# The start of a two-block transformer kernel: first loads spread over four queues, router weights by rows of eight

## Chip, cores and metric

The kernel runs on one core of one Trainium2 chip. The metric is the device time of one execution in microseconds (us), as the median of several runs. All numbers are float32.

## What is computed

256 tokens of width 1024 pass through two blocks. The first block has two layers: a pooling mixer, then latent attention, each followed by a mixture of experts (32 experts, two per token). The second block has a state-space and a matrix-memory branch, cross attention to 256 memory rows and a convolutional feed-forward part. What matters here is the first layer and its router:

```python
x = x + pool_mixer(rms_norm(x, pool_norm[l]), pool_w[l], pool_b[l], pool_scale[l])
h = rms_norm(x, ffn_norm[l])
gp = softmax(h @ rg_w + rg_b)                    # group of experts
el = h @ re_w + re_b                             # expert in the group
y  = (silu(xr @ w_gate[e]) * (xr @ w_up[e])) @ w_down[e]   # for every expert's rows
mem_n = rms_norm(mem, mem_norm_g)                # keys and values of the cross attention
```

`pool_mixer` takes for each channel group the mean over a trailing window minus the token, a 256x256 product per group, adds `pool_b` and scales by `pool_scale`.

## The kernel before

Each engine has its own program, written by hand in the order in which it runs; semaphores tie them together. Weights stream through a ring of six places of 2 MB in SBUF ("slabs"): SP issues the load of a slab when PE is through with the one that held its place. The slabs come in one fixed order: the first keys of the memory (XK0), 96 slabs of the experts of layer 0 (gate, up and down for each expert), 11 of the attention, 96 of the experts of layer 1, then the second block. Three slabs of each expert layer go to spare room, among it the place of the residual X, which is parked in HBM meanwhile (`park_x`, L615, `load_over_x`, L631).

Before the first slab SP issues, in this order: the residual X (L539), seven small vectors (L546), the pooling weights `pool_w` (L549), thirteen more vectors and three small tensors of the state-space branch (L546, L552, L553), the memory rows (L561), and four loads of the router (L556 to L559). ACT issues the constants, the pooling band, `pool_b`, `pool_scale` and `ffn_gain` (L1559 to L1564).

Then layer 0 goes in a chain. ACT squares X and takes roots (`norm`, L1573, L1575). DVE scales (L1976) into XN. PE multiplies with the band (L832, L833). DVE and ACT evacuate (L1985, L1584), and PE multiplies with `pool_w` (L842). ACT norms the memory rows in the same way (`mem_norm`), and DVE takes their reciprocals (L2009). POOL scales `pool_b` (L2644), spreads a small vector (L2646) and adds the bias to both halves of X (L2651). DVE then adds the product to X in four pieces (L2015, L2016), and X is ready. PE turns X, block by block, by transposes (`turn`, L752), turns the memory rows, and forms the router's products (L869). DVE picks experts, PE sorts the tokens (L900) and forms memory keys (L797), and the experts begin (L957). Layer 1 turns X and forms the router's products in the same way.

`keep_busy` (L819) issues products whose result nobody reads, so that PE is not idle. The names `arena`, `ring` and `XN` in the rows are SBUF buffers; most small tensors, the memory rows and the pooling weights among them, lie in `arena`.

Of the kernel before, what the change touches and what calls it, by code (L numbers as in the profile page):

```python
# [25 lines left out]
P = 128  # L26
# [3 lines left out]
KD = D // P  # L30
EPS = 1e-6
# [23 lines left out]
SLOTS = T * TOP_K  # L55
# [29 lines left out]
def side_by_side(widths):  # L85
    at, cols = 0, {}
    for name, n in widths:
# [6 lines left out]
                                    ("iota", SLOTS), ("group", EXPERTS), ("causal_mask", P), ("eps", 1),  # L94
# [4 lines left out]
def constants():  # L99

    c, st = np.zeros((P, CONST_N), np.float32), np.zeros((P, STAGE_N), np.float32)

    def put(name, a):
        into, (at, n) = (c, CONST_COLS[name]) if name in CONST_COLS else (st, STAGE_COLS[name])
        into[:, at:at + n] = np.asarray(a, np.float32).reshape(-1, n)

    row, col = np.arange(P)[:, None], np.arange(P)[None, :]
    put("ident", row == col)
    put("ones", np.ones((P, P)))
    put("tri_incl", row <= col)  # L110
# [11 lines left out]
    put("eps", np.full((P, 1), EPS))  # L122
# [18 lines left out]
VECTORS = (("pool_norm", 8), ("ffn_norm", 16), ("kv_in_norm", 8), ("attn_norm", 8), ("kv_norm", 2),  # L141
# [117 lines left out]
FIRST_VECTORS = 7  # L259
# [62 lines left out]
def program(nc, a, out):  # L322
    with ExitStack() as ctx:
# [21 lines left out]
        ffn_gain = sbuf("ffn_gain", [P, 2, KD])  # L345
        PS = ctx.enter_context(nc.psum_tensor("PS", [P, 8, 512], F32))
# [23 lines left out]
        ident, ones, eps = cc("ident"), cc("ones"), cc("eps")  # L370
# [36 lines left out]
        hTf = hT[:, :, :].rearrange("p k n -> p (k n)")  # L407
        slots = hTf[:, 0:2 * TOP_K * T].rearrange("p (v n) -> p v n", v=2)
# [124 lines left out]

        block = ctx.enter_context(nc.Block())
# [3 lines left out]
        def _(sp):  # L538
            sp.dma_start(X[:, :, :], a["x"].rearrange("b (t p) d -> p (b t) d", p=P)).then_inc(s["x_loaded"], 16)  # L539

            def vectors(parts, loaded):
                for name, first, at, m in parts:
                    src = a[name]
                    dims = " ".join(f"a{i}" for i in range(len(src.shape)))
                    src = src.rearrange(f"{dims} -> ({dims})").rearrange("(r p) -> r p", p=P)
                    sp.dma_start(vec_rows[at % P:at % P + m, at // P, :], src[first:first + m, :]).then_inc(s[loaded], 16)  # L546

            vectors(VEC_PARTS[:FIRST_VECTORS], "vec_loaded")
            sp.dma_start(pool_w, a["pool_w"].rearrange("a g (c p) d -> p (a g c) d", p=P)).then_inc(s["pool_loaded"], 16)  # L549
            vectors(VEC_PARTS[FIRST_VECTORS:], "vec2_loaded")  # L550
            for at, name in ((0, "s5_lam_re_2"), (S5J, "s5_lam_im_2")):
                sp.dma_start(s5_rows[at:at + S5J, :], a[name][0].rearrange("(j g) p -> j (g p)", g=2)).then_inc(s["s5_loaded"], 16)  # L552
            sp.dma_start(ldt2[32:32 + S5J, :], a["s5_log_dt_2"][0].rearrange("(j g) -> j g", g=2)).then_inc(s["s5_loaded"], 16)  # L553

            def router_loads(layer):
                sp.dma_start(rw[:, :, 0:GROUPS], a["router_group_w"][layer].rearrange("(k p) g -> p k g", p=P)).then_inc(s["row_loaded"], 16)  # L556
                sp.dma_start(rw[:, :, GROUPS:], a["router_expert_w"][layer].rearrange("(k p) g -> p k g", p=P)).then_inc(s["row_loaded"], 16)
                sp.dma_start(rb[:, 0:GROUPS], a["router_group_b"][layer].partition_broadcast(P)).then_inc(s["row_loaded"], 16)
                sp.dma_start(rb[:, GROUPS:], a["router_expert_b"][layer].partition_broadcast(P)).then_inc(s["row_loaded"], 16)  # L559

            sp.dma_start(memt, a["mem_2"].rearrange("b (t p) d -> p (b t) d", p=P)).then_inc(s["mem_loaded"], 16)  # L561
            router_loads(0)

            sp.wait_ge(s["vec2_loaded"], 16 * (len(VEC_PARTS) - FIRST_VECTORS))
            sp.wait_ge(s["pool_loaded"], 16 * 3)

            def loads_ahead():

                router_loads(1)
# [16 lines left out]
            def experts(layer, n0):  # L586
# [30 lines left out]
                def load_over_x():  # L617

                    name = ("ffn0", "ffn1")[layer]
                    sp.wait_ge(s["x_loaded"], 16 * (2 + 2 * layer))  # L620
# [116 lines left out]
        def _(pe):  # L737
# [8 lines left out]
            def turn(v, bank=4):  # L746
# [73 lines left out]

            pe.wait_ge(s["const_loaded"], 16)
            keep_busy(7, 8)
# [23 lines left out]
            def moe(layer, name, n0):  # L846
# [9 lines left out]
                turn(X)  # L856
# [14 lines left out]
                if layer == 0:  # L871
                    pe.wait_ge(s["vec2_loaded"], 16 * (len(VEC_PARTS) - FIRST_VECTORS))
# [4 lines left out]
                    pe.wait_ge(s["s5_loaded"], 16 * 3)  # L877
# [363 lines left out]
            def mix():  # L1241
                pe.wait_ge(s["s5_loaded"], 16 * 12)
# [307 lines left out]
        def _(act):  # L1550
# [7 lines left out]

            act.dma_start(const[:, :], a["const"]).then_inc(s["const_loaded"], 16)  # L1559
            act.dma_start(band, a["inverse_counts"]).then_inc(s["band_loaded"], 16)  # L1560
            act.dma_start(pool_b, a["pool_b"].rearrange("a g d -> (a g d)").partition_broadcast(P)).then_inc(s["pool_loaded"], 16)
            act.dma_start(pool_scale, a["pool_scale"][0].partition_broadcast(P)).then_inc(s["pool_loaded"], 16)

            act.dma_start(ffn_gain[:, :, :], a["ffn_norm"].rearrange("l (p k) -> p l k", p=P)).then_inc(s["gain_loaded"], 16)  # L1564

            def norm(name, src=X, ready=None, each=1):
# [3 lines left out]
                for t in range(TT):  # L1570
# [4 lines left out]
                    act.activation(rms[:, t:t + 1], ssq[:, t:t + 1], ACT.Sqrt, bias=eps, scale=1.0 / D).then_inc(s["norm_rms"], 1)  # L1575

# [39 lines left out]
            act.wait_ge(s["x_loaded"], 16)  # L1616
            act.wait_ge(s["const_loaded"], 16)
            norm("pool")
# [21 lines left out]
            def moe(layer, name, n0):  # L1640
# [4 lines left out]
                hT_upper(name, ["ffn_norm"], KD * layer)  # L1645
# [20 lines left out]
                act.wait_ge(s["gain_loaded"], 16)  # L1666
# [289 lines left out]
        def _(dve):  # L1956
# [20 lines left out]

            def hT_lower(name, gains, at=0, dsts=(hT,), bank=4, col=vec):
# [19 lines left out]
            dve.wait_ge(s["x_loaded"], 16)  # L1998
# [4 lines left out]

            norm("pool")
# [16 lines left out]
            def moe(layer, name, n0):  # L2021
# [3 lines left out]
                hT_lower(name, ["ffn_norm"], KD * layer)  # L2025
# [95 lines left out]
                dve.wait_ge(s["gain_loaded"], 16)  # L2121
# [21 lines left out]
                def experts(windows):  # L2143
# [70 lines left out]
                    dve.wait_ge(s["x_loaded"], 16 * (3 + 2 * layer))  # L2214
# [419 lines left out]
        def _(pool):  # L2634
# [75 lines left out]
            def s5_tables():  # L2710
# [23 lines left out]
                pool.wait_ge(s["s5_loaded"], 16 * 5)  # L2734
# [54 lines left out]
```

## Time and profile before

| | |
|---|---|
| median of 3 runs | 1687.35 us (1687.29 to 1689.33) |
| the profiled execution | 1685.24 us |
| its span, first to last instruction | 1683.5 us |
| PE busy | 1598.2 us, 95% |
| DVE, ACT, POOL busy | 456.9, 234.3, 96.7 us |
| DMA | 512.46 MB, mean 304 GB/s over the span |
| granted clock of PE | 1.00 in all 40 slices |
| chain that ended last | PE 62%, DMA 31%, DVE 4% |

A row's time is counted from the start of the span. The profiled execution takes 1.7 us more than its span, for what lies around it. DMA issues are no busy time of an engine; in the timeline they stand as SPq and ACTq, with the time that the issuing engine's queue was held. The time "to landing" runs from the issue to the arrival of all bytes.

### The profile page before, as it was taken

The page shows a single profiled execution, that of the slowest core. Times are in us where ns is not written, and L with a number is a line of the kernel's source. Part 1 is how long each engine was busy: PE and PEld are TensorE (multiplying, and loading weights), DVE is VectorE, ACT ScalarE, POOL GpSimd, SP SyncE. Part 2 cuts the span into 40 slices and gives each one's busy share as a digit, 9 for nine tenths or more (in the row PEclk, how much of TensorE's full clock was granted, in tenths as well). Part 3 has the DMA queues.
Part 4 walks back from the last instruction along what each step waited for, and adds up shares of the span by engine and source line. Part 5 has one row for each costly group of instructions (what it writes and reads, how often), then busy time and mean ns, then how long its engine had stood idle before and what let it go on. Part 6 is the DMA issues. An engine that isn't in the chain of part 4 may idle for free.

```text
span 1683.5 us, 21965 instructions
## 1 busy us (share of the span) xinstructions
PE 1598.2 (95%) x9007; PEld 994.0 (59%) x9007; DVE 456.9 (27%) x985; ACT 234.3 (14%) x519; POOL 96.7 (6%) x165
## 2 busy tenths in 40 slices
PE   7999998898989999999998888989999999999998
PEld 7755544444445765755544444447568857788843
DVE  4311111111112332312211111114986411344411
ACT  4110000000002131101000000003122212200000
POOL 2300000000000000009400000000000000000000
PEclk9999999999999999999999999999999999999999
DMA  9999999999998734799999999999332453444400
GB/s 319 417 424 424 426 426 426 426 426 426 427 424 301 246 122 177 292 405 423 428 426 427 425 426 426 427 423 364 117 117 100 150 200 100 163 150 150 150 25 25
DMA packets 107943, 512.46 MB, mean 304 GB/s; under 512 B 17034, under 2 KB 46315, under 8 KB 74091
## 3 DMA queue, kind: packets, MB, share of 16 engines
q1 hardware_dynamic: 105595, 506.24, 75.0%
q10 hardware_dynamic: 2288, 5.40, 0.9%
q8 instruction: 40, 0.66, 0.2%
q14 instruction: 20, 0.16, 0.0%
HBM read 506.38 MB, written 5.24 MB: 304 GB/s over the span
## 4 chain that ended last, share of the span: by engine, by line
PE 62%; DMA 31%; DVE 4%; SPq 1%; issue 1%; ACT 0%; POOL 0%; DVEq 0%; ACTq 0%; POOLq 0%
DMA ring<-in_w_up 30%; PE PS L957 14%; PE PS L1514 9%; PE PS L1001 5%; PE PS L1225 5%; PE PS L1526 4%; PE PS L986 3%; PE PS L900 2%; PE PS L1433 2%; PE PS L1204 2%; PE PS L812 2%; PE PS L1475 2%; PE PS L1408 2%; PE PS L797 1%; PE PS L1417 1%; DMA ring<-in_x_wkv 1%
## 5 line engine op out<-in xcount | busy, mean ns | idle before, releaser
L957 PE MATMUL PS<-ring,arena 128*64 128x256 f32 x3968 | 449.2, 381 | 55.6 <-DMA ring<-in_w_up 43.6
L957 PEld LDWEIGHTS PS<-ring,arena 128*64 128x64 f32 x3968 | 287.6, 137 | 237.5 <-DMA ring<-in_w_up 60.9
L1001 PE MATMUL PS<-ring,arena 128*64 128x512 f32 x992 | 226.5, 598 | 1.2 <-ACT arena L1693 1.2
L2170 DVE TENSOR_TENSOR arena<-PS,arena 128x256 f32<-128x256 f32 x64 | 27.2, 425 | 720.5 <-ACT arena L1685 720.5
L1001 PEld LDWEIGHTS PS<-ring,arena 128*64 128x64 f32 x992 | 66.2, 136 | 152.9 <-issue 152.9
L1514 PE MATMUL PS<-hT,ring 128*128 128x256 f32 x640 | 138.3, 379 | 0.0
L1514 PEld LDWEIGHTS PS<-hT,ring 128*128 128x128 f32 x640 | 121.6, 190 | 16.5
L986 PE MATMUL PS<-arena,hT 64*128 64x512 f32 x512 | 127.2, 615 | 1.2 <-ACT arena L1702 1.2
L1693 ACT ACTIVATE arena<-PS 128x256 f32<-128x256 f32 x64 | 24.6, 384 | 508.4 <-PE PS L973 508.4
L1225 PE MATMUL PS<-hT,ring 128*128 128x256 f32 x384 | 85.8, 384 | 0.0
L1702 ACT ACTIVATE arena<-PS 128x512 f32<-128x512 f32 x64 | 38.2, 597 | 306.2 <-PE PS L1001 306.2
L1225 PEld LDWEIGHTS PS<-hT,ring 128*128 128x128 f32 x384 | 73.6, 193 | 11.2 <-issue 1.2
L1526 PE MATMUL PS<-ring,arena 128*128 128x512 f32 x176 | 75.7, 592 | 0.0
L986 PEld LDWEIGHTS PS<-arena,hT 64*128 64x128 f32 x512 | 44.1, 186 | 39.9 <-issue 30.2
L1526 PEld LDWEIGHTS PS<-ring,arena 128*128 128x128 f32 x176 | 33.4, 190 | 41.7 <-issue 41.4
L2182 DVE SCALAR_TENSOR_TENSOR hT<-hT,arena 128x512 f32<-128x512 f32 x64 | 50.5, 789 | 0.4 <-PE PS L986 0.2
L2353 DVE TENSOR_SCALAR arena<-PS,VT 128x256 f32<-128x256 f32 x48 | 23.0, 537 | 77.5 <-PE PS L1514 77.4
L2358 DVE SCALAR_TENSOR_TENSOR arena<-PS,VT,arena 128x255 f32<-128x255 f32 (+2 forms) x104 | 43.5, 476 | 1.1
L2164 DVE COPY arena<-arena 128x512 f32 (+1 forms) x64 | 28.7, 448 | 29.4 <-issue 22.2
L973 PEld LDWEIGHTS PS<-const,arena 128*128 128x128 f32 x128 | 20.3, 206 | 24.8 <-issue 24.7
L900 PE MATMUL PS<-arena,XN 128*128 128x256 f32 x128 | 32.3, 409 | 0.9 <-DVE arena L2095 0.9
L900 PEld LDWEIGHTS PS<-arena,XN 128*128 128x128 f32 x128 | 31.2, 335 | 3.2 <-issue 2.9
(434 smaller groups left out, 1417.3 us busy)
## 6 DMA issues: line engine op xcount, KB each, us to landing
ring<-in_w_gate SPq DMA_DIRECT2D x62, 2048.0 KB, 25.5
ring<-in_w_up SPq DMA_DIRECT2D x62, 2048.0 KB, 25.6
ring<-in_w_down SPq DMA_DIRECT2D x62, 2048.0 KB, 24.6
ring<-in_f_w_up SPq DMA_DIRECT2D x22, 1024.0 KB, 6.6
ring<-in_w_in SPq DMA_DIRECT2D x9, 2048.0 KB, 18.8
ring<-in_f_w_down SPq DMA_DIRECT2D x5, 2048.0 KB, 8.0
arena<-in_w_gate SPq DMA_DIRECT2D x2, 2048.0 KB, 23.9
ring<-in_x_wkv SPq DMA_DIRECT2D x2, 2048.0 KB, 8.4
```

Source lines behind the costliest of these rows:

```text
L812: mm = pe.matmul(PS[:, 1, :], hT[:, k, t * P:(t + 1) * P], w[:, k, :], start=(k == 0), stop=(k == KD - 1))
L900: mm = pe.matmul(PS[:, 4 * half + c // 2, c % 2 * T:(c % 2 + 1) * T], XN_rows[:, t, c, :], sel[:, t, half * T:(half + 1) * T], start=(t == ...
L957: mm = pe.matmul(PS[half * WINDOW:(half + 1) * WINDOW, bank, m * half_f:(m + 1) * half_f], xw[bank][:, k, :], mat(k, F_EXP)[:, half * half ...
L986: mm = pe.matmul(PS[:, 4 + 2 * t + half, :], buf[rows, t * P:(t + 1) * P], y2[rows, :], start=first, stop=last, skip_group_check=True)
L1001: mm = pe.matmul(PS[half * WINDOW:(half + 1) * WINDOW, 3, :], hidT[:, w, k * WINDOW:(k + 1) * WINDOW], mat(k, D)[:, half * 512:(half + 1) ...
L1204: mm = pe.matmul(PS[:, 2 + 2 * half + t, :], oT[:, h, t * P:(t + 1) * P], w[:, h, :], start=(h == 0), stop=(h == HEADS - 1))
L1225: mm = pe.matmul(PS[:, bank + b, f % 2 * T:(f % 2 + 1) * T], w[:, k, f * P:(f + 1) * P], x[:, k, :], start=(k == 0), stop=(k == kx - 1))
L1514: mm = pe.matmul(PS[:, 2 * (j % 2) + h, f * T:(f + 1) * T], w[:, k, h, f * P:(f + 1) * P], x[:, k, :], start=(k == 0), stop=(k == KD - 1))
L1526: mm = pe.matmul(PS[:, 4 + 2 * t + half, :], gF[:, c, t * P:(t + 1) * P], w[:, c - 4 * j, half * 512:(half + 1) * 512], start=(c == 0), st ...
L1702: act.activation(y2, PS[:, 3, :], ACT.Copy).then_inc(g["y_sbuf"], 1)
L2182: dve.scalar_tensor_tensor(gates2, slots[:, 0, :], slot_of[:, w, bass.ds(linear(e, 1, 0), 1)], slots[:, 1, :], ALU.is_equal, ALU.mult).the ...
L2358: ins = dve.scalar_tensor_tensor(v, ps(f)[:, 0:T - back], taps[f][back], v, ALU.mult, ALU.add)
```

## The change

- X is loaded in two halves, one by SP and one by ACT, each first in its queue.
- ACT issues, behind the constants, the four loads of the router, and at its end the memory rows. SP keeps six vectors and `pool_w`; behind them it waits for the three tensors of the pooling and issues the slabs.
- POOL issues the remaining 13 vectors and the three small tensors. Its bias add waits for all of them, as before.
- The router's weights are loaded so that partition p holds rows 8p to 8p+7 (`"(p k) g"` in place of `"(k p) g"`), in both layers. To match, `turn` reads X with a step of 8 columns (`X_rows`), and the gain is read from `ffn_gain`, which has that order. `ffn_norm` leaves the small vectors.
- The constant eps is set by DVE, not loaded. PE's first products, 20 in place of 8, read a tile set by DVE and no longer wait for the constants.
- On DVE the norm of X comes ahead of the copy of the small vectors.

```diff
         def _(sp):
-            sp.dma_start(X[:, :, :], a["x"].rearrange("b (t p) d -> p (b t) d", p=P)).then_inc(s["x_loaded"], 16)
...
+            sp.dma_start(X[:, 0, :], a["x"].rearrange("b (t p) d -> p (b t) d", p=P)[:, 0, :]).then_inc(s["x_loaded"], 16)
+            vectors(sp, VEC_PARTS[:FIRST_VECTORS], "vec_loaded")
             sp.dma_start(pool_w, a["pool_w"].rearrange("a g (c p) d -> p (a g c) d", p=P)).then_inc(s["pool_loaded"], 16)
...
-            sp.wait_ge(s["vec2_loaded"], 16 * (len(VEC_PARTS) - FIRST_VECTORS))
             sp.wait_ge(s["pool_loaded"], 16 * 3)
...
+        def router_loads(eng, layer):
+            eng.dma_start(rw[:, :, 0:GROUPS], a["router_group_w"][layer].rearrange("(p k) g -> p k g", p=P)).then_inc(s["row_loaded"], 16)
+            eng.dma_start(rw[:, :, GROUPS:], a["router_expert_w"][layer].rearrange("(p k) g -> p k g", p=P)).then_inc(s["row_loaded"], 16)
+            eng.dma_start(rb[:, 0:GROUPS], a["router_group_b"][layer].partition_broadcast(P)).then_inc(s["row_loaded"], 16)
+            eng.dma_start(rb[:, GROUPS:], a["router_expert_b"][layer].partition_broadcast(P)).then_inc(s["row_loaded"], 16)
...
-                            mm = pe.transpose(PS[:, bank + j, at:at + P], v[:, t, c * P:(c + 1) * P], ident)
+                            part = v[:, t, c * P:(c + 1) * P] if rows is None else rows[:, t, c, :]
+                            mm = pe.transpose(PS[:, bank + j, at:at + P], part, ident)
...
+            pe.wait_ge(s["dve_step"], 2)
+            for _ in range(20):
+                pe.matmul(PS[:, 7, 0:P], warm, warm, start=True, stop=True)
             pe.wait_ge(s["const_loaded"], 16)
-            keep_busy(7, 8)
...
+            act.dma_start(X[:, 1, :], a["x"].rearrange("b (t p) d -> p (b t) d", p=P)[:, 1, :]).then_inc(s["x_loaded"], 16)
             act.dma_start(const[:, :], a["const"]).then_inc(s["const_loaded"], 16)
+            router_loads(act, 0)
             act.dma_start(band, a["inverse_counts"]).then_inc(s["band_loaded"], 16)
...
+            act.dma_start(memt, a["mem_2"].rearrange("b (t p) d -> p (b t) d", p=P)).then_inc(s["mem_loaded"], 16)
...
+            vectors(pool, VEC_PARTS[FIRST_VECTORS:], "vec2_loaded")
+            for at, name in ((0, "s5_lam_re_2"), (S5J, "s5_lam_im_2")):
+                pool.dma_start(s5_rows[at:at + S5J, :], a[name][0].rearrange("(j g) p -> j (g p)", g=2)).then_inc(s["vec2_loaded"], 16)
+            pool.dma_start(ldt2[32:32 + S5J, :], a["s5_log_dt_2"][0].rearrange("(j g) -> j g", g=2)).then_inc(s["vec2_loaded"], 16)
             pool.wait_ge(s["pool_loaded"], 16 * 3)
             step(pool.tensor_tensor(pool_b, pool_b, pool_scale, ALU.mult))
-            pool.wait_ge(s["s5_loaded"], 16 * 3)
+            pool.wait_ge(s["vec2_loaded"], 16 * SECOND_LOADS)
```

ACT's program at its start, before: five loads, then the table load and the first norm of X.

```order
L1559 DMA const<-in_const 128x1193
L1560 DMA arena<-in_inverse_counts 128x1536
L1561 DMA arena<-in_pool_b 128x1024
L1562 DMA arena<-in_pool_scale 128x1024
L1564 DMA ffn_gain<-in_ffn_norm 128x2x8
L1569 ACT_TABLE_LOAD
L1569 ACTIVATE stat<-const 1x1
L1573 ACTIVATE XN,stat<-X 128x1024
```

The same place now:

```order
L1555 DMA X<-in_x 128x1024
L1556 DMA const<-in_const 128x1192
L545 DMA arena<-in_router_group_w 128x8x4
L546 DMA arena<-in_router_expert_w 128x8x32
L547 DMA arena<-in_router_group_b 128x4
L548 DMA arena<-in_router_expert_b 128x32
L1558 DMA arena<-in_inverse_counts 128x1536
L1559 DMA arena<-in_pool_b 128x1024
L1560 DMA arena<-in_pool_scale 128x1024
L1561 DMA arena<-in_mem 128x2x1024
L1563 DMA ffn_gain<-in_ffn_norm 128x2x8
L1568 ACT_TABLE_LOAD
```

Eleven loads now stand ahead of the table load and the norm, six more than before; the band and the pooling tensors come behind the four of the router.

POOL's program at its start, before (the last of these rows adds the bias to X):

```order
L2633 UNCONDITIONAL_BRANCH
L2644 ISA
L2644 TENSOR_TENSOR arena<-arena 128x1024
L2646 COPY arena<-arena 16x128
L2651 TENSOR_TENSOR X<-X,arena 128x1024 x2
```

And now, from the twelfth of its sixteen loads on:

```order
L542 DMA arena<-in_f_conv_w 5x128
L542 DMA arena<-in_f_conv_b 44x128
L2652 DMA arena<-in_s_lam_re 16x128
L2652 DMA arena<-in_s_lam_im 16x128
L2653 DMA arena<-in_s_log_dt 16x2
L2655 ISA
L2655 TENSOR_TENSOR arena<-arena 128x1024
L2657 COPY arena<-arena 16x128
L2662 TENSOR_TENSOR X<-X,arena 128x1024 x2
```

POOL had nothing ahead of its first operation but the wait for the pooling tensors; it now issues sixteen loads first.

## Rows read from the trace of the kernel before

**Rows 1.** Chain of waits, whole span; columns: start us, us, what

```profile
19.65 4.68 POOL X L2651 x2
29.82 3.71 PE PS L752 x32
46.29 8.02 PE PS L900 x32
54.30 4.32 PE PS L797 x20
58.62 7.06 PE PS L957 x64
...
209.62 23.31 DMA ring<-in_w_up
```

**Rows 2.** Timeline, PE, ACT and DVE, 6 to 30 us; start, duration, instruction, [idle before]

```profile
6.41 3.78 PE L819 MATMUL PS<-const 128*128 128x128 f32 x16 [6.41 <-DMA const<-in_const]
11.30 1.83 PE L819 MATMUL PS<-const 128*128 128x128 f32 x14
13.60 0.70 PE L832 MATMUL PS<-arena,XN 128*128 128x256 f32 x2 [0.47 <-DVE XN L1976]
...
6.43 1.28 ACT L1569 ACT_TABLE_LOAD   x1 [6.43 <-DMA const<-in_const]
8.92 1.04 ACT L1573 ACTIVATE XN<-X 128x1024 f32<-128x1024 f32 x1
19.14 0.84 ACT L1584 ACTIVATE arena<-PS,VT 128x256 f32<-128x256 f32 x2 [0.41 <-PE PS L833]
21.31 0.20 ACT L1569 ACTIVATE stat<-const 1x1 f32<-1x1 f32 x1 [1.33 <-DMA arena<-in_mem]
23.95 0.30 ACT L1575 ACTIVATE stat<-stat,const 128x1 f32<-128x1 f32 x1
...
29.07 0.69 DVE L2016 TENSOR_TENSOR X<-X,arena 128x512 f32<-128x512 f32 x1
```

**Rows 3.** Timeline, DMA issues by SP, 4 to 23 us

```profile
4.42 2.42 SPq L546 DMA_DIRECT2D arena<-in_mix_norm_g  x1
...
14.08 0.41 SPq L553 DMA_DIRECT2D arena<-in_s_log_dt  x1
...
15.00 0.47 SPq L556 DMA_DIRECT2D arena<-in_router_group_w  x1
...
15.52 1.44 SPq L557 DMA_DIRECT2D arena<-in_router_expert_w  x1
...
17.00 3.93 SPq L558 DMA_DIRECT2D arena<-in_router_group_b  x1
...
20.97 0.43 SPq L559 DMA_DIRECT2D arena<-in_router_expert_b  x1
...
21.51 1.24 SPq L580 DMA_DIRECT2D ring<-in_x_wkv  x1
```

**Rows 4.** Timeline, DMA issues by ACT, 0 to 4 us (first and last of five)

```profile
0.75 0.45 ACTq L1559 DMA_DIRECT2D const<-in_const  x1
...
2.94 0.63 ACTq L1564 DMA_DIRECT2D ffn_gain<-in_ffn_norm  x1
```

**Rows 5.** Timeline, DMA issues by SP, 545 to 553 us (router of layer 1)

```profile
545.91 3.79 SPq L557 DMA_DIRECT2D arena<-in_router_expert_w  x1
549.75 3.15 SPq L558 DMA_DIRECT2D arena<-in_router_group_b  x1
```

**Rows 6.** Windows: stretch, us, busy of PE, PEld, DVE, ACT, POOL, PEclk, DMA, GB/s

```profile
20.00:22.00 2.00, 2.00 (x11) 1.74 (x10) 0.00 (x0) 0.69 (x2) 2.00 (x2) 1.00 0.37 54
```

**Rows 7.** Loads issued at 99.96, 580.35 and 727.50 us; KB, us to landing

```profile
ring<-in_w_gate SPq DMA_DIRECT2D x1, 2048.0 KB, 9.4
...
ring<-in_w_gate SPq DMA_DIRECT2D x1, 2048.0 KB, 7.8
...
ring<-in_w_gate SPq DMA_DIRECT2D x1, 2048.0 KB, 8.0
```

More of the change, by code:

```diff
@@ L368, in bc @@
             return v.to_broadcast([P, *shape])
-        ident, ones, eps = cc("ident"), cc("ones"), cc("eps")
+        ident, ones, eps = cc("ident"), cc("ones"), eps_at[:, 0:1]
         ssq, rms, rinv = stat[:, 0:2], stat[:, 2:4], stat[:, 4:6]
@@ L532, in program, with vectors @@
         gain2 = ar(7680, D)
+        def vectors(eng, parts, loaded):
+            for name, first, at, m in parts:
+                src = a[name]
+                dims = " ".join(f"a{i}" for i in range(len(src.shape)))
+                src = src.rearrange(f"{dims} -> ({dims})").rearrange("(r p) -> r p", p=P)
+                eng.dma_start(vec_rows[at % P:at % P + m, at // P, :], src[first:first + m, :]).then_inc(s[loaded], 16)
+        def router_loads(eng, layer):
[3 more added lines that the diff above has]
+            eng.dma_start(rb[:, GROUPS:], a["router_expert_b"][layer].partition_broadcast(P)).then_inc(s["row_loaded"], 16)
         block = ctx.enter_context(nc.Block())
@@ L538, in _ @@
         def _(sp):
-            sp.dma_start(X[:, :, :], a["x"].rearrange("b (t p) d -> p (b t) d", p=P)).then_inc(s["x_loaded"], 16)
[L541 to L546, printed above, removed]
@@ L555, in router_loads @@
[L555 to L559, printed above, removed]
@@ L744, in slab_wait, with turn @@
                     pe.wait_ge(loaded(n), slab_bytes_due(n))
-            def turn(v, bank=4):
+            def turn(v, bank=4, rows=None):
                 for j in range(KD // 2):
@@ L855, in moe @@
                 pe.wait_ge(s["x_ready"], MOE_X[layer])
-                turn(X)
+                turn(X, rows=X_rows)
                 if layer == 0:
@@ L1575, in norm, with router_gain @@
                     act.activation(rms[:, t:t + 1], ssq[:, t:t + 1], ACT.Sqrt, bias=eps, scale=1.0 / D).then_inc(s["norm_rms"], 1)
+            def router_gain(layer):
+                return lambda name, c: ffn_gain[:, layer, c:c + 1]
             def hT_upper(name, gains, at=0, dsts=(hT,), bank=4, col=vec):
@@ L1614, in norm_halves @@
                             half(t)
-            act.wait_ge(s["x_loaded"], 16)
+            act.wait_ge(s["dve_step"], 2)
+            act.wait_ge(s["x_loaded"], 32)
+            norm("pool")
             act.wait_ge(s["const_loaded"], 16)
-            norm("pool")
             act.wait_ge(s["vec_ready"], 1)
@@ L1644, in moe @@
                     act.wait_ge(s["hm_moved"], 2)
-                hT_upper(name, ["ffn_norm"], KD * layer)
+                act.wait_ge(s["gain_loaded"], 16)
+                hT_upper(name, ["ffn_norm"], col=router_gain(layer))
                 if layer:
@@ L1976, in norm, with router_gain @@
                         dve.tensor_scalar(XN[:, t, :], src[:, t, :], rinv[:, t:t + 1], None, ALU.mult).then_inc(s["norm_xn"], 1)
+            def router_gain(layer):
+                return lambda name, c: ffn_gain[:, layer, c:c + 1]
             def hT_lower(name, gains, at=0, dsts=(hT,), bank=4, col=vec):
@@ L1996, in scale_turned @@
                        .then_inc(s["h_scaled"], 1)
-            dve.wait_ge(s["x_loaded"], 16)
+            step(dve.memset(eps, EPS))
+            step(dve.memset(warm, 1.0))
+            dve.wait_ge(s["x_loaded"], 32)
+            norm("pool")
             dve.wait_ge(s["vec_turned"], 1)
@@ L2024, in moe @@
                     dve.wait_ge(s["hm_moved"], 2)
-                hT_lower(name, ["ffn_norm"], KD * layer)
+                dve.wait_ge(s["gain_loaded"], 16)
+                hT_lower(name, ["ffn_norm"], col=router_gain(layer))
                 norm(name)
```

34 lines of the change are left out of this document (13 added, 21 removed).

## The prediction

> **What bounds the kernel now.** I read the chain of waits first, for what the prologue is worth; then the timeline of the first 60 us, engine by engine; then the windows and the landings of the slabs, to see whether an earlier transfer or an earlier release of a place counts. The chain [rows 1] runs through POOL's bias add at 19.65, PE's turn of X at 29.82, the sort at 46.29 and the first expert at 58.62. From there PE is the chain until 209.62; then the waits for slabs take over to the end of layer 0. So the experts start under PE and end under the DMA, and the same happens in layer 1.
>
> The reader should see two things in the rest. First, X is ready at 29.76 [rows 2], by DVE's last addition, and two waits end together before it: POOL's bias adds end at 24.33 [rows 1], and ACT's norm of the memory rows, which began at 21.31 [rows 2] when those rows had landed, ends at 24.25 [rows 2]. DVE's four pairs of additions then take 5.4 us. Second, SP was busy issuing until 21.4 and issued the first slab at 21.51 [rows 3]; from 20 to 22 us the DMA engines were busy for 0.37 of the time, at 54 GB/s [rows 6]. That hole is what an earlier first slab would fill.
>
> But the hole is not on the path for long. A 2 MB load into a quiet queue lands after 7.8 us, and the load issued at 99.96, when PE freed a place, landed after 9.4 [rows 7]. So at 100 us the stream of slabs is only 9.4 - 7.8 = **1.6 us** behind PE's releases. If all slabs come earlier by more than that, SP waits for a place, and PE decides. In layer 1 the load issued at 727.50 took 8.0 us [rows 7]: there the slack is 0.2 us already. What counts is therefore when PE gets to the experts.
>
> **The change, part by part.** Durations are of the profiled execution (1685.24 us, its span of 1683.5 and 1.7 around it), which lies 2.1 us under the median of 1687.35; differences are carried over to the median.
>
> *ACT's issues.* The norm of X now stands behind eleven loads. The five old ones took from 0.75 to 3.57 [rows 4], 2.82 us. Half of X and the memory rows are plain loads at 0.49 each with the gap. The router's four took 0.47, 1.44, 3.93 and 0.43 on SP [rows 3], and in layer 1 the two in the middle 3.79 and 3.15 [rows 5]. The second of them had much queued ahead of it in both places; on ACT there are only half of X and the constants, so I take 0.45 for it. The third came behind two loads of 1024 pieces each, as it does here, so I keep 3.93. With gaps the four take 5.44. ACT is free at 0.75 + 2.82 + 0.98 + 5.44 = 10.0 us. The ends: 6.5 if each of the four costs 0.45, and 13.3 with 3.79 for the second. The table load of 1.28, which lay under the wait for X at 6.43 [rows 2], now comes after it: the first square starts at 11.4 in place of 8.92 [rows 2], **2.5 us later**; with the ends, 1.0 earlier to 5.8 later. X itself lands earlier, and that is hidden.
>
> *The chain to X.* From that square to the end of ACT's evacuation at 19.98 [rows 2] each step waits for the one before: ACT's roots, DVE's scaling, PE's band products from 13.60, DVE and ACT. It moves by 2.5 as a whole, to 22.5. The band, fourth from the end of ACT's list, is issued at about 7 us and wanted at 16. The memory rows have landed by then (before, ACT stood idle for 1.33 us for them [rows 2]), so the norm of the memory rows starts at 22.5 in place of 21.31: X is ready **1.2 us later**. PE's product with `pool_w` ends at 28.5, before DVE's last pair needs it.
>
> *POOL.* Its sixteen loads are the same tensors as the stretch of SP's list from 4.42 to 14.49 [rows 3], 0.63 us each. No row shows a load issued by POOL. Between the shortest issue there, 0.41, and the longest, 3.93 [rows 3], I take the mean, 0.63: POOL is through at 10.5 and then waits for the pooling tensors. ACT issues those by 8.9, and I expect them at about 15. Scaling `pool_b` takes 2.35, like one of the bias adds [rows 1], the small copy 0.4 with its gaps, and the bias adds start at about 17.8. They may start as late as 19.65 + 1.2 = 20.85 before they count, so a load may cost up to (20.85 - 0.4 - 2.75) / 16 = 1.1 us. Cost here: nothing, hidden under ACT's chain.
>
> The Trainium skill, "SBUF — State Buffer", section "SBUF: two separate sides", speaks against this queue: GpSimd writes the descriptors of its own loads and is locked out while VectorE runs an operation in a two-port mode; a load of about 620 ns took 3100 there. By an estimate with that figure for all sixteen, POOL would be through at 50 us, and X ready some 35 us later; with 620 ns nothing changes. No row here can show which; DVE has next to nothing to run in the first 11 us.
>
> *PE's early products.* They start on DVE's tile at about 1 us. The first sixteen records of L819 took 3.78 us, 236 ns each, and fourteen later ones 1.83, 131 each [rows 2]: PE starts at half pace, as at 1.2 GHz in place of 2.4, though the granted clock reads 1.00. Forty records and the seven products behind the vectors keep it active to about 10 us; then it idles until 16. If the pace falls again, the band products cost up to 3.78 - 1.88 = 1.9 us more. I take 0, since before the slow stretch PE had never run at all, and keep 1.9 as the end.
>
> *The turn of X.* X is now read with a step of 8. The sort reads its operand that way already: 8.02 us for 32 records, 250 ns, against 4.32 for 20, 216 ns, for the keys right behind it [rows 1]. I take the difference, 34 ns, for each of the 16 transposes: **0.5 us**. The ends are 0, hidden under the transposes' own 116 ns (3.71 for 32 [rows 1]), and 16 x (250 - 116) = 2.1. It stands on the chain in both layers.
>
> *Slabs.* SP now issues seven loads and waits for the pooling tensors, so the first slab goes out at about 15 in place of 21.51 [rows 3], 6.5 earlier. Cover for the memory rows and the vectors is ample. eps, the constants' one column less and the gain from another tile cost nothing.
>
> *Sum.* Experts of layer 0 start 1.2 + 0.5 = 1.7 later. The end of layer 0 moves by 1.7 - 1.6 = +0.1, since the slabs' earlier start allows the full 1.6. Layer 1 adds 0.5 - 0.2 = +0.3. In all **+0.4**: 1685.6 for the profiled execution, **1687.8** as the median.
>
> **The rivals.**
>
> *The issues are cheap.* If the new order of the router's rows lets ACT issue freely, the square starts 1.0 earlier and the evacuation ends at 19.0. With memory rows and bias in time, X is ready 2.3 earlier. Then layer 0 gains 2.3 - 0.5 + 1.6 = 3.4, which the slabs allow (first one due by 18.1), layer 1 loses 0.3: 3.1 less, **1684.3**. With a free turn it is 1683.4. For it: with the new order a partition reads one run of HBM in place of eight. Against: the pieces in SBUF stay as small, and both layers' rows show long issues.
>
> *POOL becomes the bound (slower).* If each of its loads costs more than 1.1 us, the bias adds come late, and all of the chain behind them. At 1.5 they start at 0.4 + 24 + 2.75 = 27.2 in place of 19.65 [rows 1]: X 7.5 later, layer 0 +7.5 + 0.5 - 1.6 = 6.4, in all +6.7, **1694.1**. For it: POOL had no loads in this kernel, so its price is open. Against: only the sum of sixteen counts, and it has 17.7 us.
>
> *The slabs start no earlier.* Band, `pool_b` and `pool_scale` stand behind the router's loads on ACT, and SP waits for them. If that wait ends at 21.5 as before, the move does nothing for the slabs, and POOL's bias starts at 21.5 + 2.75 = 24.25: 4.6 later. Layer 0 +4.6 + 0.5 - 1.6 = 3.5, in all +3.8, **1691.2**. For it: the longest issues of the list stand right ahead of these tensors. Against: less of the traffic competes with them.
>
> **How the numbers follow.** Forecast 0.38, cheap issues 0.32, POOL 0.14, late pooling tensors 0.16. A measurement can tell about 0.2%, 3.4 us, from no change. Cheap issues reach that only with most of the turn hidden: 0.14 faster. POOL's case brings 0.13 slower, the late tensors 0.09, the upper ends of the forecast 0.01: 0.23 slower. The same: 0.63. The range goes from 1683.4, the best of the cheap case, to 1692.0, above the late tensors and the forecast with ACT at 13.3; it leaves out most of POOL's case and some of the ends, under 0.2.
>
> **What would show it.** ACT's table load at 10 us, after an issue of 3 to 4 us, shows the first step; the norm of the memory rows right after ACT's evacuation, with no wait, the second; POOL's bias adds ahead of DVE's first addition, the third. Transposes of X above 116 ns show the turn, a first slab at 15 us the slabs, and a load near 100 us that lands after 7.8 to 8 us, that PE decides. An X that is ready before 29 or after 33 us makes the prediction wrong, and so does an end of layer 0 that follows the first slab.

## The result, and the profile after

The changed kernel takes **1694.26 us** as the median of six runs (1692.72 to 1698.39), against 1687.32 for the kernel before in the same session. The ratio is 1.0047, with a 95% interval of 1.0037 to 1.0057: slower by 7 us, and outside my range of 1683.4 to 1692.0. The profiled execution took 1693.57 us, its span is 1691.4, 7.9 longer than before.

I read the prologue first. Timeline of ACT, changed kernel, 0 to 25 us (start us, us, instruction, [idle before]); the ACTq rows are DMA issues:

```profile
2.35 1.80 ACTq L546 DMA_DIRECT2D arena<-in_router_expert_w  x1
4.19 3.61 ACTq L547 DMA_DIRECT2D arena<-in_router_group_b  x1
...
10.74 0.57 ACTq L1563 DMA_DIRECT2D ffn_gain<-in_ffn_norm  x1
11.40 1.28 ACT L1568 ACT_TABLE_LOAD   x1 [11.40 <-issue]
...
12.81 1.04 ACT L1572 ACTIVATE XN<-X 128x1024 f32<-128x1024 f32 x1
...
23.97 0.84 ACT L1586 ACTIVATE arena<-PS,VT 128x256 f32<-128x256 f32 x2 [0.39 <-PE PS L830]
24.70 0.19 ACT L1568 ACTIVATE stat<-eps_at 1x1 f32<-1x1 f32 x1
```

ACT issued until 11.31 us. The first square starts at 12.81 in place of 8.92 [rows 2], 3.9 later, though both halves of X had landed by 6 us (4.8 and 5.2 us after their issues at 0.75 and 0.76). The norm of the memory rows starts at 24.70, right after the evacuation, with no wait: that step stands as forecast, only later.

The same stretch on PE; L829 and L830 are the band products, L747 turns X:

```profile
9.23 1.83 PE L814 MATMUL PS<-const 128*128 128x128 f32 x14
16.67 1.22 PE L829 MATMUL PS<-arena,XN 128*128 128x256 f32 x2 [5.61 <-DVE XN L1979]
...
18.11 1.06 PE L829 MATMUL PS<-arena,XN 128*128 128x256 f32 x2
...
20.49 0.60 PE L829 MATMUL PS<-arena,XN 128*128 128x256 f32 x2
...
23.77 7.07 PE L839 MATMUL PS<-arena 128*128 128x256 f32 x32
30.68 3.06 PE L814 MATMUL PS<-const 128*128 128x128 f32 x26
33.58 1.92 PE L747 MATMUL PS<-const,X 128*128 128x128 f32 x16
...
41.38 4.65 PE L792 MATMUL PS<-arena,ring 128*128 128x256 f32 x14
```

After 5.61 us of idle the first three pairs of band products (256 columns) take 1.04 to 1.22 us, later ones 0.60: half pace. The window of 10 to 20 us has a granted clock of 0.67, that is 1.2 GHz for part of it. From the first band product to L839 it takes 7.10 us, 5.34 before. The strided turn of X takes 1.92 us for 16 records, 1.97 before: nothing lost there. The keys at 41.38, behind 32 records of the router's products, are slow again (the keys at 46.90 take 3.27 us for as many records).

DVE's last addition, POOL and the first slab of the changed kernel, same view:

```profile
32.44 0.69 DVE L2023 TENSOR_TENSOR X<-X,arena 128x512 f32<-128x512 f32 x1
...
9.19 0.48 POOL L2653 DMA_DIRECT2D arena<-in_s_log_dt  x1
18.10 2.34 POOL L2655 TENSOR_TENSOR arena<-arena 128x1024 f32<-128x1024 f32 x1 [8.43 <-DMA arena<-in_pool_scale]
...
20.87 4.67 POOL L2662 TENSOR_TENSOR X<-X,arena 128x1024 f32<-128x1024 f32 x2
...
18.05 0.39 SPq L574 DMA_DIRECT2D ring<-in_x_wkv  x1
```

X is ready at 33.13 in place of 29.76. POOL's sixteen loads were through at 9.67, its bias adds at 25.54, ahead of DVE's first addition at 27.73. The first slab went out at 18.05, 3.5 earlier than before, and that brought little: in the chain of waits the first expert comes 4.36 later than at 58.62 [rows 1], and the last expert of layer 0 3.42 later. Before:

```profile
498.61 3.67 PE PS L957 x32
```

and in the changed kernel:

```profile
62.98 7.30 PE PS L953 x63
...
502.03 3.67 PE PS L953 x32
```

The other 4.5 us of span lie behind layer 0, in places that the change doesn't touch or where it costs nothing (the strided turn of layer 1 takes 1.95 us, the plain one 1.91). PE, last group of attention, before:

```profile
627.97 2.05 PE L1187 MATMUL PS<-arena 128*128 128x128 f32 x16 [1.11 <-ACT arena L1762]
```

and in the changed kernel, with the keys behind the router's products of layer 1:

```profile
631.67 3.48 PE L1183 MATMUL PS<-arena 128*128 128x128 f32 x16 [1.11 <-ACT arena L1765]
...
668.64 3.66 PE L866 MATMUL PS<-arena,hT 128*128 128x36 f32 x32
672.13 5.38 PE L792 MATMUL PS<-arena,ring 128*128 128x256 f32 x16
```

The same instructions behind the same idle of 1.11 us ran at full pace in one execution and at half pace in the other (+1.4 us). The keys lost the pace behind 3.5 us of products 36 columns wide, with no idle at all (3.70 us for the 16 records before).

### The profile page after: what moved, and what is told of

It reads as the page before. It is cut to its first block, busy times and chain, and to the rows that moved or that the text cites. A ratio compares the mean times of both kernels' runs of the same rounds, so it can differ in the third digit from the quotient of the medians.

```text
span 1691.4 us, 22014 instructions
## 1 busy us (share of the span) xinstructions
PE 1609.3 (95%) x9031; PEld 1005.0 (59%) x9031; DVE 457.5 (27%) x987; ACT 234.2 (14%) x519; POOL 105.8 (6%) x181
## 4 chain that ended last, share of the span: by engine, by line
PE 64%; DMA 30%; DVE 4%; SPq 1%; ACTq 1%; ACT 1%; issue 0%; DVEq 0%
DMA ring<-in_w_up 29%; PE PS L953 15%; PE PS L1510 9%; PE PS L997 5%; PE PS L1221 5%; PE PS L1522 4%; PE PS L982 2%; PE PS L896 2%; PE PS L1429 2%; PE PS L1200 2%; PE PS L807 2%; PE PS L1404 2%; PE PS L1471 2%; PE PS L792 1%; DMA ring<-in_x_wkv 1%; PE PS L1413 1%
## 5 line engine op out<-in xcount | busy, mean ns | idle before, releaser
L792 PE MATMUL PS<-arena,ring 128*128 128x256 f32 x128 | 32.8, 411 | 1.6 <-DMA ring<-in_x_wkv 1.6
```

The source lines that it names most:

```text
L792: mm = pe.matmul(PS[:, bank, col + i * T:col + (i + 1) * T], w[:, k, f * P:(f + 1) * P], x[:, k, :], start=(k == 0), stop=(k == KD - 1), s ...
```

## The experiments

Twelve runs: both kernels again, and ten that differ from one of them in a stated edit. Each is timed against the kernel before in its own session (median there 1687.34 to 1687.39). Behind a median stands the ratio to it, with its 95% interval in brackets.

**1. Both kernels once more.** No edit.

> The changed kernel once more, for a second profile: of its 7.9 us of longer span some 3.4 lie in the first MoE stage and the rest in stretches of half pace on PE and in one landing, at 632 us, 672 us, and 1145 to 1180 us. Theory A (these stretches follow from where PE's idle time falls, and so repeat when the timing repeats): 1692.5 to 1695, and a granted clock below 1.00 in the same four windows, 10 to 20, 624 to 636, 664 to 696 and 1157 to 1188 us. Theory B (they come by chance): the first window again, the later ones elsewhere or not at all, and a span 1 to 4 us away from 1691.4.

> The kernel before once more, for a second profile; its first lies 2.1 us under the median of its runs. Theory A (stretches of half pace in the later stages come and go from one execution to the next, in this kernel too): the stretch up to the experts of layer 0 stays (58.6), and one or more of the windows 620 to 640, 664 to 696, 1130 to 1157 and 1157 to 1190 show another granted clock than in the first profile (1.00, 1.00, 1.00, 0.95), with the span moved by 1 to 3 us. Theory C (only a later start brings them): the four clocks as in the first profile, span 1683 to 1684.

The changed kernel: 1693.0 us, 1.0041 [1.0028, 1.0054], profiled span 1689.2. The kernel before: one execution, span 1686.3, against 1683.5. Windows, first profile of before (us, busy time of PE, PEld, DVE, ACT, POOL, then the granted clock, DMA share, GB/s):

```profile
620.00:640.00 20.00, 17.56 (x72) 10.23 (x71) 2.00 (x3) 6.25 (x14) 1.89 (x1) 1.00 0.61 236
...
1157.00:1190.00 33.00, 33.00 (x177) 28.01 (x177) 22.65 (x42) 6.07 (x8) 0.00 (x0) 0.95 0.86 311
```

The second profile of before:

```profile
620.00:640.00 20.00, 17.56 (x67) 11.07 (x66) 2.00 (x3) 5.28 (x13) 1.89 (x1) 0.91 0.61 236
...
1157.00:1190.00 33.00, 33.00 (x162) 28.01 (x162) 20.05 (x36) 5.59 (x7) 0.00 (x0) 0.84 0.77 280
```

The changed kernel, first and then second profile:

```profile
620.00:640.00 20.00, 17.56 (x70) 11.13 (x69) 4.61 (x6) 6.26 (x14) 1.14 (x1) 0.91 0.58 229
```

```profile
10.00:20.00 10.00, 5.38 (x24) 4.65 (x23) 2.82 (x7) 4.15 (x8) 1.82 (x1) 0.67 1.04 354
620.00:640.00 20.00, 17.56 (x74) 10.31 (x73) 3.39 (x5) 6.26 (x14) 1.90 (x1) 1.00 0.60 236
```

The keys behind the router, in the first profile of before:

```profile
37.45 3.29 PE L797 MATMUL PS<-arena,ring 128*128 128x256 f32 x14
```

and in the second, with the last expert of layer 0 (at 498.61 in the first):

```profile
36.70 4.98 PE L797 MATMUL PS<-arena,ring 128*128 128x256 f32 x14
...
497.70 3.67 PE PS L957 x32
```

So the half pace at 10 to 20 us belongs to the change (1.00 in both profiles of before); that at 620 to 640 comes and goes in both kernels, and so does that of the keys behind the router. The kernel before, with its experts at 58.62 and 58.65, differed by 0.91 us at the end of layer 0 and by 2.8 us of span between two executions. My single profile of before was a lucky one, 2.1 us under its median, and part of the 4.5 us is that.

**2. PE kept busy up to the band products.**

```diff
-            keep_busy(7, 7)
+            keep_busy(7, 28)
```

> 28 in place of 7 products of constants behind the turn of the first vectors, so that PE has no idle from 11.1 to 16.7 us. Theory A (the 5.6 us of idle cost the pace of the band products): these run at full pace from the start, 0.6 us for a pair of records in place of 1.1, ACT's evacuation ends at 22.9 in place of 24.8, X is ready 1.9 us earlier and the time is 1691.5 to 1693. Rival (the half pace has another source, the landing of slabs or the weights' reads): the first band products take 1.1 us again and the time stays at 1694.3.

1689.32 us, 1.0016 [1.0007, 1.0025]: 3.7 to 4.9 us less than the changed kernel by products that nobody reads, and 2 us less than I expected. On PE:

```profile
9.15 6.52 PE L814 MATMUL PS<-const 128*128 128x128 f32 x56
16.46 0.70 PE L829 MATMUL PS<-arena,XN 128*128 128x256 f32 x2 [0.80 <-DVE XN L1979]
...
39.24 3.29 PE L792 MATMUL PS<-arena,ring 128*128 128x256 f32 x14
```

The band products start 0.2 earlier and run at full pace; X is ready at 31.47. The keys behind the router kept the pace too; that this is the fill's doing is not shown, since they are slow or not in either kernel. The experts start at 60.42, 2.3 to 2.6 earlier than in the changed kernel, and the rest came in the later stretches, where its cause is open. This is the change with its pace kept: +1.8 us at the experts, +1.9 at the end.

The profiles of all the kernels agree on the band products. In nine PE had been idle for at most 0.87 us ahead of them, and they took 5.4 to 5.5 us; in the other five, behind 3.07 to 5.61 us of idle, 7.1 to 8.5 us.

**3. A later start alone.** In the kernel before, and in the kernel of experiment 2:

```diff
-                    keep_busy(7, 13)
+                    keep_busy(7, 31)
```

> The kernel before, with 31 in place of 13 products of constants ahead of the first turn of X: PE turns X at about 33.0 in place of 29.8 us, without an idle, and the experts start at about 61.8, near where the changed kernel starts them (62.7 and 63.0). Theory A (a later start is carried to the end in full, since the slabs leave no slack, and the half pace of the later stages is a thing of its own): before + 3.2, 1690.6, with the windows of layer 1 at the granted clock of before. Theory B (the slabs give 1.6 us back, as I forecast): 1689.0. Theory C (the later start itself brings the half pace between 620 and 700 us and the late landing at 1155): 1692.5 to 1695, with clock and landing as in the changed kernel.

> The changed kernel with PE filled up to the band products (28 in place of 7 products), which took 4 to 5 us off it, and 18 more products ahead of the first turn of X, so that the experts start at about 62.6, as late as in the changed kernel, but with no half pace before them. Theory A (the start is carried, the later stretches are separate): the filled kernel's 1689.3 + 2.2 = 1691.5. Theory C (the late start brings the later stretches with it): 1693 to 1695, near the changed kernel's 1693 to 1694.3.

1691.33 us (1.0026 [1.0016, 1.0037]) and 1693.06 us (1.0035 [1.0024, 1.0047]). The first moved the experts by 2.8 and the end by 3.9. In the second they start at 64.5, 2 us later than I meant, so it went 5.9 and the end 5.7; that its time lies in theory C's range says nothing, then. Theory A is the nearest, within 1.1 us: a later start is carried to the end. Its other half did not hold: the granted clock of the first was 0.95 in 664 to 696 us and 0.90 in 1157 to 1190, against 1.00 and 0.95 before. The slabs gave back 0.5 in the first (layer 0 ends 2.34 later), not 1.6. The late landing at 1155, which theory C wanted, came in neither.

**4. The old order of the router's rows,** with plain turns and the gain from the turned vectors (the first diff line stands for both loads):

```diff
-  rearrange("(p k) g -> p k g", p=P)
+  rearrange("(k p) g -> p k g", p=P)
-                turn(X, rows=X_rows)
+                turn(X)
```

> The router's rows in their old order of features (eight runs per partition), X turned by contiguous columns and the gain from the turned vectors again, in both layers; the queues as changed. Theory A (the strided turn costs nothing; it took 1.92 us for 16 records where the plain one took 1.97): no change from the changed kernel beyond 1 us, 1693 to 1695.5, and ACT's second and third load of the router again at 1.8 and 3.6 us. Rival (the turn and the new order cost 0.5 us in each layer, as I forecast): 1693.3 or less, with the turn itself shorter; or the old order makes ACT's issues longer, by up to 2 us, and the time goes to 1696.

1693.76 us, 1.0033 [1.0020, 1.0047]: no difference from the changed kernel (1693.0 and 1694.26). ACT's second and third loads of the router took 1.86 and 3.28 us, so their new order is not what makes them long or short. The strided turn costs nothing that shows.

**5. The router's loads elsewhere.** On SP behind `pool_w`, or on ACT behind the first norm of X:

```diff
-            router_loads(act, 0)
+            router_loads(sp, 0)
```

```diff
             norm("pool")
+            router_loads(act, 0)
```

> The router's four loads of layer 0 go back to SP, behind pool_w; all else as changed. Theory A (ACT's issues of 11.3 us hold the first square): ACT is through with its issues at about 4.8 us, the first square starts at about 6.2 when X has landed, PE goes from its warm products to the band products with hardly an idle, so at full pace; the memory rows or POOL's bias adds end last, and X is ready at 25.5 to 28 in place of 33.1. The experts of layer 0 start 5 to 7 us earlier than in the changed kernel: 1685 to 1689. Rival (the loss lies elsewhere, in POOL's queue, the strided turn or later stages): X is ready earlier, but the time stays within 2 us of 1694.3.

> The router's four loads of layer 0 stay on ACT, but behind the first norm of X, at about 10 us; seven loads stand ahead of the norm. With the loads on SP behind pool_w the square started at 7.2, but pool_w landed only at 19.7, POOL waited for it, and nothing was gained. Theory A (the order of the loads decides: the router's small pieces kept pool_w and the slabs back): square at about 7, pool_w and the pooling tensors land by 14, POOL's bias adds run 17 to 21.7, PE goes from band products to pool_w's product with under 1 us of idle, X is ready at 26.5 to 28.5, and the experts start 5 to 6 us earlier than in the changed kernel: 1684 to 1687.5, less than before. Rival (ACT's long issues now hold its own evacuation, due at 15.4): the issues take 6.5 us or more and end after 17, X is ready at 29 to 31, 1687 to 1690.

1695.49 us (1.0052 [1.0038, 1.0066]) and 1693.73 us (1.0041 [1.0029, 1.0053]): both misses. The square did start at 7.2 and 7.3, and the band products ran at full pace at 11.1, but X was ready at 32.6 in both: PE waited about 3 us for `pool_w`, and the product with it ran at 8.86 us in place of 7.07. SP and POOL with the loads on SP:

```profile
5.53 10.17 SPq L546 DMA_DIRECT2D arena<-in_router_expert_w  x1
...
19.74 2.35 POOL L2655 TENSOR_TENSOR arena<-arena 128x1024 f32<-128x1024 f32 x1 [9.92 <-DMA arena<-in_pool_w]
```

ACT's issues with the loads behind the norm, and its evacuation:

```profile
11.36 7.62 ACTq L547 DMA_DIRECT2D arena<-in_router_group_b  x1
19.02 1.54 ACTq L548 DMA_DIRECT2D arena<-in_router_expert_b  x1
20.69 1.57 ACT L1585 ACTIVATE arena<-PS,VT 128x256 f32<-128x256 f32 x4 [10.58 <-issue]
```

and the landing of `pool_w` and `pool_scale` there (KB, us from issue to landing):

```profile
arena<-in_pool_w SPq DMA_DIRECT2D x1, 1024.0 KB, 16.0
...
arena<-in_pool_scale ACTq DMA_DIRECT2D x1, 512.0 KB, 11.6
```

In the changed kernel `pool_w`, issued at 3.59 as here, landed after 9.3 us, and it was `pool_scale`, issued late by ACT, that POOL waited for. When ACT issued freely, `pool_w` landed at 19.6, and POOL waited for that: the one wait took the other's place. That ACT's large loads take `pool_w`'s share of the transfer engines is my reading; no run changes them alone. The longest issue among the router's loads was 3.61 us early in ACT's list, 7.62 later, 10.17 on SP.

**6. The vectors on POOL alone,** in the kernel before: the moves of the sixteen loads, and nothing else of the change.

```diff
-            vectors(VEC_PARTS[FIRST_VECTORS:], "vec2_loaded")
+            vectors(pool, VEC_PARTS[FIRST_VECTORS:], "vec2_loaded")
```

> The kernel before with one part of the change alone: the small vectors and the three loads of the s5 parameters go by POOL's queue; SP keeps X, the first vectors, pool_w, the memory rows and the router's rows ahead of the slabs. Theory A (POOL's sixteen loads cost nothing; SP is about 10 us earlier with memory rows and router): the loads take 0.5 us each on POOL, the first slab goes out near 13 to 16 in place of 21.5, but POOL still waits for pool_w, which the router's pieces may hold back as in the run before (landed 19.7 there): X is ready between 29 and 33, so 1686.5 to 1691. Rival (POOL's queue is what costs): POOL's loads end after 17 us, its bias adds come late and X is ready after 33: over 1691.

1688.51 us, 1.0006 [0.9997, 1.0014]: no difference that the runs can tell. POOL's loads took 0.5 us each and cost nothing; SP then spent the time on the router's loads (5.56 us for one), so the first slab went out at 20.15, not at 13 to 16.

**7. Fewer pieces.** The router's weights land as one run per partition in a tile of their own, and DVE copies them into place.

```diff
-            router_loads(act, 0)
+            router_rows(act)      # "(p k) g -> p (k g)"
+            dve.tensor_copy(rw[:, :, GROUPS:], rw_in[:, KD * GROUPS:] ...)
```

> As changed, but the router's rows of layer 0 land as one run per partition in a tile of their own, and DVE copies them into place: 256 pieces in place of 2048, the same order of queues. Theory A (ACT's issues were long for the number of pieces): the four loads take 0.4 to 0.7 us each in place of 0.64, 1.80, 3.61 and 0.45, ACT is through at about 7 us, the first square starts at about 8.2 in place of 12.8. But all of ACT's large loads then go out sooner and share the transfer engines with pool_w, whose pieces are 1 KB: it lands at 18 to 20, POOL's bias adds end at 26 to 27 and X is ready at 31.5 to 32.6, with PE idle before pool_w's product and at half pace in it: 1690.5 to 1693.5. Rival (the issues are long for another reason, the state of the queue): the third load again takes 3 us or more, nothing changes.

In a second kernel 12 products of constants follow the band products:

```diff
+            keep_busy(3, 12)
             pe.wait_ge(s["pool_loaded"], 16 * 3)
```

> The kernel with the staged rows, and 12 products of constants between the band products and the wait for pool_w, so that PE isn't idle there. Theory A (half pace after an idle adds its own 2 to 3 us): pool_w's product runs at full pace (7.07 us for 32 records), the keys behind the router's products too (3.3 us for 14), and the time is 1.5 to 3 us under that with the staged rows alone. Rival (PE is not on the chain there, POOL is): the same time within 1 us.

1695.98 us (1.0051 [1.0038, 1.0064]) and 1691.76 us (1.0030 [1.0020, 1.0040]). Both lie outside what I expected. The cause of the long issues is shown, in the first:

```profile
2.16 0.82 ACTq L549 DMA_DIRECT2D mtmp<-in_router_expert_w  x1
3.01 0.50 ACTq L550 DMA_DIRECT2D arena<-in_router_group_b  x1
...
20.64 2.36 POOL L2667 TENSOR_TENSOR arena<-arena 128x1024 f32<-128x1024 f32 x1 [10.97 <-DMA arena<-in_pool_scale]
```

With 256 pieces in place of 2048 the second and third loads take 0.82 and 0.50 us. But POOL now waits until 20.64 for `pool_scale` (I had expected `pool_w`), and X is ready at 33.51: here a transfer is what POOL waits for, no longer an issue. The fill was a miss as I put it. The idle lay ahead of the band products, which waited for the band, so the half pace stayed there, and the fill delayed `pool_w`'s product to 25.43 and X to 34.41. Its median is still 4 us less, and not by the theory I gave: the first kernel stood 1.63 us inside its first expert with no wait that the profile shows, as both kernels of experiment 5 did (1.65 and 1.78). Why is open.

**8. An order by due time.** Staged rows; ACT issues X, constants, band, pooling tensors and gain, norms X, and only then issues the router's rows and the memory rows; POOL no longer waits for `pool_w`.

```diff
             norm("pool")
+            router_rows(act)
+            act.dma_start(memt, ...)
-            pool.wait_ge(s["pool_loaded"], 16 * 3)
+            pool.wait_ge(s["pool_loaded"], 16 * 2)
```

> An order by due time: staged rows; ACT issues half of X, constants, band, pool_b, pool_scale and gain, loads its table, takes the first norm, and only then issues the router's four loads and the memory rows; pool_w counts on a semaphore of its own kind, so that POOL waits for pool_b and pool_scale alone; 6 products of constants ahead of pool_w's product. Theory A (what each transfer waits behind decides): the first square starts at about 6, pool_scale lands at 14 to 15, POOL's bias adds end at 22, the memory rows land at 18 to 19.5, X is ready at 27 to 28.5 in place of 29.8 before, and the experts start 1.5 to 2.5 us earlier than before: 1684.5 to 1686.5. Rival (the traffic of the first 20 us is the bound whatever the order): X is ready at 30 to 32, 1687.5 to 1690.

1688.12 us, 1.0002 [0.9994, 1.0011] (one of twelve executions took 7248 us and is not in the ratio). On ACT, DVE and POOL:

```profile
5.84 1.04 ACT L1580 ACTIVATE XN<-X 128x1024 f32<-128x1024 f32 x1
...
20.02 0.20 ACT L1576 ACTIVATE stat<-eps_at 1x1 f32<-1x1 f32 x1 [2.62 <-DMA arena<-in_mem]
...
7.64 0.75 DVE L1990 TENSOR_SCALAR XN<-X,stat 128x1024 f32<-128x1024 f32 x1
...
7.69 0.80 POOL L542 DMA_DIRECT2D arena<-in_f_conv_b  x1
...
14.16 2.35 POOL L2669 TENSOR_TENSOR arena<-arena 128x1024 f32<-128x1024 f32 x1 [3.94 <-DMA arena<-in_pool_scale]
```

X is ready at 28.46, 1.3 before the kernel before; now the memory rows decide. X came as theory A had it (27 to 28.5); the time did not and lies in the rival's range. So the same three queues (SP, ACT and POOL; the title's four is a miscount) with another order win back the 5 to 6 us that the change lost, and no more: a gain of 1.2 us at the experts did not show in the median. No kernel here beats the one before.

All kernels together, by the end of the first expert's gate and up products in the profile, against the medians (differences from the kernel before, us):

| kernel | first expert's products end | median |
|---|---|---|
| order by due time (8) | -1.2 | +0.8 |
| vectors on POOL alone (6) | +1.3 | +1.1 |
| pace kept (2) | +1.8 | +1.9 |
| later start (3) | +2.8 | +3.9 |
| the change, two profiles | +4.6, +4.1 | +6.9, +5.6 |
| old order of rows (4) | +4.2 | +6.4 |
| staged rows and fill (7) | +5.4 | +4.4 |
| router behind the norm (5) | +5.8 | +6.4 |
| staged rows (7) | +5.9 | +8.6 |
| pace kept, later start (3) | +5.9 | +5.7 |
| router on SP (5) | +5.9 | +8.1 |

The end follows the first expert about one to one, from 1.0 us under it to 2.7 over.

## Why the prediction was wrong

- **PE's pace: this step failed.** I took 0 for the idle between the early products and the band products and kept 1.9 as an end, "since before the slow stretch PE had never run at all". It had run here, and the pace fell all the same. The band products took 1.76 us more (2.20 in the second profile). The keys behind the router were slow too, which put them ahead of the ranks on the chain (+0.6); as they were slow in the second profile of before as well, that part need not be the change's. Experiment 2 takes the half pace away, and with it 3.7 to 4.9 us, down to +1.9 in place of my +0.4. (The end of 1.9 was read too high: 16 records at 131 ns are 2.1 us, which leaves 1.7.)
- **Luck in the sum.** With the pace kept the experts start 1.8 later, and I had 1.7. But the terms were wrong: ACT's issues cost 1.4 more than I took, DVE's earlier scaling gave back 0.82 that I had not seen, and the turn's 0.5 is not there.
- **ACT's issues: right mechanism, mis-sized.** The third load took 3.61 (I had 3.93), but the second took 1.80 where I had 0.45, for want of "much queued ahead". Experiment 7 shows the price to be that of the many pieces. ACT was through at 11.31, not 10.0, and the square came 3.9 later in place of 2.5. With +3.89 for the square, +1.76 for the pace and -0.82, since DVE no longer copies the vectors ahead of the scaling, the evacuation ends 4.83 later, as measured (24.81 against 19.98).
- **The wait for the memory rows** went as forecast, 1.33 us absorbed; X is 3.4 later, not 1.2.
- **The turn of X: mis-sized.** I took 0.5 in each layer; it is 0 (1.92 us against 1.97, and experiment 4).
- **PE's filler, missed.** Its 13 products start behind `pool_w`'s product and end at 33.74, behind X: the turn starts 0.4 us later behind X than before, where PE had 0.90 us of idle to spare.
- **The slabs' slack: this failed too.** The load issued at 104.59 landed after 7.9 us, so PE decided there, as I said. But the end of layer 0 got back 0.9 and 1.3 us in the two profiles of the change, 0.5 in experiment 3 and nothing in experiment 2 (+1.8 at the experts, +2.1 at the end of layer 0), not 1.6. Against the second profile of before, whose layer 0 ended 0.91 sooner after the same start, that is 0.0 and 0.4 for the change and a loss in experiments 2 and 3. So no gain is shown beyond what one execution differs from the next.
- **POOL: right, by little.** Loads at 0.48 to 0.77 us against 0.63, nothing on the path. (The shortest issue of that stretch of SP's list is 0.31, not 0.41; the mean stands.) The bias adds began at 20.87, and I had given 20.85 as the latest that does not count; what hid them was the lateness of ACT's chain. With the pace kept (experiment 2) they began at 21.38 and DVE waited 0.23 us for them. The Trainium skill's warning ("SBUF — State Buffer", section "SBUF: two separate sides"), by which the loads would have waited for VectorE, did not show in the changed kernel, where DVE ran nothing while POOL issued. In experiments 5 and 8 the scaling of X came earlier and met the last loads. Four loads that began within a scaling took 0.63 to 0.80 us in place of 0.48 to 0.53, and each ended 0.09 to 0.10 us behind the scaling (8.49 against 8.39 in the rows of experiment 8). So these traces agree with the warning, though they do not show the mode of the scaling, at a price of 0.15 to 0.3 us a load, far from the 3.1 us a load of the estimate, and none of it was on the path. The rival of the slabs and pooling tensors coming late was not it either: the slabs' 18.05 is earlier than before, and POOL's 18.10 (16.62 before) stayed hidden.
- **The rest** is a size I could not have read from one profile: 1.5 to 2.5 us of the 5.6 to 6.9 are not explained by the later start. Stretches of half pace and a late landing (1.61 us of waiting at 1155) hold them in these profiles, but such stretches come and go in the kernel before, and a wait of 0.95 us for the same slab stands at 1149 in its second profile. Whether the change makes them likelier is open.

## What to carry to other kernels

Splitting first loads over more queues moves issue time, not transfers. That is what the Trainium skill says ("DMA: Bandwidth & Descriptors", section "Issuing engines are not separate DMA queues"), and the runs agree: `pool_w`, issued at 3.6 to 3.7 us, landed after 9.3, 12.0, 13.4 or 16.0 us by what else had been issued. Where that section calls the issue time usually small beside the transfer, this case differs: one load of 128 KB held SP for 10.17 us. In the first 20 us 5.84 MB moved before, with the transfer engines busy for 0.92 of the time, and 5.99 MB at 0.96 in the changed kernel; the orders differed in which tensor came last. So list each load's due time, put loads of many small pieces behind everything that their engine must compute early, and look for PE's new idle when a step ahead of it moves: the idles of 3.07 to 5.61 us cost their own length here, and 1.6 to 3.0 us more in the band products behind them. And take the profile of before twice before a forecast of a few us rests on it.

## What was not expected of the hardware

- PE's pace can fall with no idle: behind 32 records of products 36 columns wide the keys took 5.38 us for 16 records, 3.70 in another execution.
- The same kernel with the same timing got a granted clock of 1.00 or 0.91 in 620 to 640 us, and 0.95 or 0.84 in 1157 to 1190.
- The issue of one of the router's loads held its engine for 0.35 to 10.17 us; the same third load took 0.50 us with 256 pieces ahead of it and 3.61 with 2048.
- A load issued by POOL while DVE scaled X ended 0.09 to 0.10 us behind the scaling, four times out of four; the loads that began before one were not held.
